# Input and latent outputs laid out in memory by token group, one row per partition and transfer

### What is the reference?

```python
a = rms_norm(h, g_pre_mix)
z = a @ w_in
c_q, c_kv, k_r, q_g, k_g, v_g, g_lr, r_g = jnp.split(z, idx, axis=-1)
...
c_kv = rms_norm(c_kv, g_kv)          # latents, 512 per token, an output
k_r = apply_rope(k_r, cos, sin)      # rotary key, 64 per token, an output
```

### What does the change do?

x is stored in memory by group, then partition, then feature block and token, so that a transfer reads one contiguous row per partition: 8 KB instead of four pieces of 2 KB for a group of 512 tokens, 1 KB instead of four pieces of 256 bytes for the 64 tokens. The outputs of the latents are laid out in the same way (8 KB rows, 1 KB for the 64 tokens), and those of the rotary keys as one row of 1 KB per partition instead of four of 256 bytes. The host's side permutes the arrays to match. The bytes of each transfer, the number of transfers, their order, their queue and every wait stay as they are, and so do all computing instructions.

```diff
-    xT_nat = din("xT_nat", [16, 128, NNAT])
+    x_nat = din("x_nat", [4, 128, 8192])
+    x_smp = din("x_smp", [128, 1024])
...
-    ckv_out = dout("ckv_out", [512, NNAT])
-    kr_out = dout("kr_out", [NNAT, 64])
+    ckv_out = dout("ckv_out", [4, 128, 2048])
+    ckvs_out = dout("ckvs_out", [128, 256])
+    kr_out = dout("kr_out", [128, 1024])
+    krs_out = dout("krs_out", [64, 64])
...
-                sp.dma_start(out=XC[n % 7].v(slice(None), slice(0, GW[g])), in_=xT_nat[kg * 4:kg * 4 + 4, :, GS[g]].rearrange("k p t -> p k t")).then_inc(*sig(f"ld_x{n % 8}", gi, 16))
+                sp.dma_start(out=XC[n % 7].v(slice(None), slice(0, GW[g])), in_=(x_nat[g] if g < 4 else x_smp)[:, kg * 4 * GW[g]:(kg + 1) * 4 * GW[g]].rearrange("p (k t) -> p k t", k=4)).then_inc(*sig(f"ld_x{n % 8}", gi, 16))
...
-                    sp.dma_start(out=kr_out[GS[g], :].rearrange("(s p) c -> p s c", p=128), in_=KRA.v()).then_inc(*sig("st_kr", gi, 16))
+                    sp.dma_start(out=kr_out[:, g * 256:(g + 1) * 256].rearrange("p (s c) -> p s c", c=64), in_=KRA.v()).then_inc(*sig("st_kr", gi, 16))
                 else:
-                    sp.dma_start(out=kr_out[GS[g], :], in_=KRA.v(0, p=slice(0, 64))).then_inc(*sig("st_kr", gi, 16))
+                    sp.dma_start(out=krs_out, in_=KRA.v(0, p=slice(0, 64))).then_inc(*sig("st_kr", gi, 16))
                 sp.wait_ge(*at("d_ko", (gi, 3)))
-                sp.dma_start(out=ckv_out.rearrange("(m p) t -> p m t", p=128)[:, :, GS[g]], in_=KO[gi % 2].v(slice(None), slice(0, GW[g]))).then_inc(*sig(f"st_ckv{gi % 2}", gi, 16))
+                sp.dma_start(out=(ckv_out[g] if g < 4 else ckvs_out).rearrange("p (m t) -> p m t", m=4), in_=KO[gi % 2].v(slice(None), slice(0, GW[g]))).then_inc(*sig(f"st_ckv{gi % 2}", gi, 16))
```

More of the change, by code:

```diff
@@ L2004, in _prep_inputs @@
         slots = xp[b] if p else np.concatenate([np.zeros((128, D), np.float32), xp[b][:1920]], axis=0)
-        m["xT_nat"] = f32(np.concatenate([slots, xs_c], axis=0).T.reshape(16, 128, NNAT))
+        m["x_nat"] = f32(slots.reshape(4, 512, 16, 128).transpose(0, 3, 2, 1).reshape(4, 128, 8192))
+        m["x_smp"] = f32(xs_c.reshape(64, 16, 128).transpose(2, 1, 0).reshape(128, 1024))
         xo = np.concatenate([xp[b].reshape(16, 128, D)[own].reshape(1024, D), xs_c], axis=0)
@@ L2047 @@
         y_s[4 * c:4 * c + 4] = yo[1024:1088].reshape(4, 16, D)
-        ck = np.asarray(r["ckv_out"]).T
-        kr = np.asarray(r["kr_out"])
+        ck = np.asarray(r["ckv_out"]).reshape(4, 128, 4, 512).transpose(0, 3, 2, 1).reshape(2048, 512)
+        cks = np.asarray(r["ckvs_out"]).reshape(128, 4, 64).transpose(2, 1, 0).reshape(64, 512)
+        kr = np.asarray(r["kr_out"]).reshape(128, 16, 64).transpose(1, 0, 2).reshape(2048, 64)
+        krs = np.asarray(r["krs_out"])
         if p == 1:
@@ L2053 @@
             gl_p[0, b] = np.asarray(r["gp_out"])
-        ckv_s[0, 4 * c:4 * c + 4] = ck[2048:2112].reshape(4, 16, 512)
-        kr_s[0, 4 * c:4 * c + 4] = kr[2048:2112].reshape(4, 16, 64)
+        ckv_s[0, 4 * c:4 * c + 4] = cks.reshape(4, 16, 512)
+        kr_s[0, 4 * c:4 * c + 4] = krs.reshape(4, 16, 64)
         gl_s[0, 4 * c:4 * c + 4] = np.asarray(r["gs_out"])
```

### Where does the old version spend its time?

The page is one execution under the profiler, slowest core; times in us unless marked ns, Lnnn a source line. Parts: engine busy times, 40 slices in busy tenths (PEclk is TensorE's granted clock), DMA queues, the critical chain, the costliest instruction groups (busy, mean ns, idle before and its releaser), DMA issues.

```text
span 2303.4 us, 38442 instructions; the slowest of 8 cores (2285.9 to 2303.4 us)
## 1 busy us (share of the span) xinstructions
PE 2048.0 (89%) x13896; PEld 1233.1 (54%) x13896; DVE 903.5 (39%) x1854; ACT 643.0 (28%) x1346; POOL 107.0 (5%) x189
## 2 busy tenths in 40 slices
PE   4869889999777787696789999999999999999599
PEld 2436444444544454464446666666666666666355
DVE  3767533332455555425562222222222100002663
ACT  3545323323444344344440111011011111111321
POOL 0000000001000101000000000000000000001000
PEclk9989999999999999898889999999999999999899
DMA  9573173466485656545447555433443334335551
GB/s 226 157 140 70 37 119 56 74 102 101 64 123 84 101 91 99 111 134 140 117 116 134 113 108 108 90 69 70 74 74 72 64 76 77 76 63 147 156 131 68
DMA packets 94152, 232.14 MB, mean 101 GB/s; under 512 B 11792, under 2 KB 57872, under 8 KB 84496
## 3 DMA queue, kind: packets, MB, share of 16 engines
q0 software_dynamic: 43792, 157.53, 39.8%
q1 hardware_dynamic: 50176, 72.16, 10.5%
HBM read 352.43 MB, written 43.14 MB: 172 GB/s over the span
## 4 chain that ended last, share of the span: by engine, by line
PE 73%; DVE 8%; DMA 7%; issue 7%; ACT 4%; DVEq 1%; ACTq 0%; SPq 0%
PE ps L1663 47%; PE ps L383 16%; PE ps L1222 8%; PE ps L1314 2%; DMA arena<-xT_nat 1%; DMA ckv_out<-arena 1%; DMA gp_out<-arena 1%; DMA arena<-xT_own 1%; DMA arena<-h_d 1%; DVE arena L1468 1%; DVE arena L1843 1%; DVE arena L1887 1%; DVE arena L1424 1%; ACT arena L1752 1%; DVE arena L1417 0%
## 5 line engine op out<-in xcount | busy, mean ns | idle before, releaser
L1663 PE MATMUL ps<-arena 128*128 128x364 bf16 (+1 forms) x7986 | 1254.5, 319 | 78.7 <-DVE arena L1853 28.9
L1663 PEld LDWEIGHTS ps<-arena 128*128 128x128 bf16 x7986 | 782.6, 98 | 550.4 <-issue 99.8
L383 PE MATMUL ps<-arena 128*128 128x512 bf16 (+8 forms) x2972 | 484.0, 325 | 63.6 <-DVE arena L845 25.7
L383 PEld LDWEIGHTS ps<-arena 128*128 128x128 bf16 (+3 forms) x2972 | 251.5, 105 | 288.0 <-issue 106.3
L1222 PE MATMUL ps<-arena 128*128 128x128 bf16 (+3 forms) x2044 | 260.1, 280 | 24.7 <-DVE arena L1468 17.9
L1876 DVE TENSOR_TENSOR arena<-ps,arena 128x364 f32<-128x364 f32 (+1 forms) x132 | 70.6, 535 | 430.4 <-PE ps L1663 429.9
L1776 ACT ACTIVATE arena<-arena 128x364 f32<-128x364 f32 (+1 forms) x132 | 67.0, 507 | 540.9 <-DVE arena L1876 540.9
L1222 PEld LDWEIGHTS ps<-arena 128*128 128x128 bf16 x2044 | 146.8, 101 | 99.2 <-issue 37.4
L1372 ACT ACTIVATE arena<-ps,arena 128x1024 bf16<-128x1024 f32 (+4 forms) x116 | 104.7, 905 | 162.9 <-DVE arena L1419 96.4
L1898 DVE TENSOR_TENSOR arena<-arena 128x364 f32<-128x364 f32 (+1 forms) x45 | 24.1, 536 | 283.9 <-ACT arena L1790 277.3
L1314 PE MATMUL ps<-arena 128*128 128x128 bf16 x704 | 60.2, 225 | 55.7 <-ACT arena L1372 16.7
(11 more groups left out here) (151 smaller groups left out, 1089.8 us busy)
## 6 DMA issues: line engine op xcount, KB each, us to landing
arena<-w_gu_p POOLq DMA_DIRECT2D x44, 1024.0 KB, 8.6
arena<-w_down_p POOLq DMA_DIRECT2D x16, 1408.0 KB, 9.9
arena<-xT_nat SPq DMA_DIRECT2D x16, 1024.0 KB, 7.1
arena<-c_ckvT POOLq DMA_DIRECT2D x16, 1024.0 KB, 17.4
arena<-c_ckv POOLq DMA_DIRECT2D x16, 1024.0 KB, 12.0
wple_d<-w_ple_p POOLq DMA_DIRECT2D x16, 576.0 KB, 10.7
arena<-wple_d POOLq DMA_DIRECT2D x16, 576.0 KB, 8.9
wo_d<-w_out_p POOLq DMA_DIRECT2D x16, 512.0 KB, 5.8
```

What stands on the lines that cost most here:

```text
L383: return pe.matmul(out, lhsT=lhsT, rhs=rhs, start=start, stop=stop, skip_group_check=True)
L1663: return pe.matmul(out, lhsT=lhsT, rhs=rhs, start=start, stop=stop, skip_group_check=True)
```

### How fast was the old version?

| what | us |
|---|---|
| time, median of 3 runs (lowest to highest) | 2300.01 (2299.43 to 2311.14) |
| the profiled execution's own time | 2305.14 |
| its span on the slowest core, core 3 (all cores 2285.9 to 2303.4) | 2303.4 |
| TensorE busy in the span | 2048.0 (89%) |
| granted clock of core 3, mean over the span; in the stretch 150 to 175 us | 0.966; 0.73 |
| load of `Wkv`: start to landing | 2.7 + 17.7 |
| load of `Wk`: start to landing | 125.7 + 17.7 |
| load of `Wgq`: start to landing | 139.9 + 20.2 |
| last latent products of `gi` 4 end (TensorE) | 153.5 |
| first long run of TensorE after the first stage | from 173.53 |

### Faster or slower?

The kernel needs nearly the same time, 0.24% less.

| | before | after |
|---|---|---|
| time, median of 21 runs each, us | 2303.78 | 2298.41 |
| ratio of the times, 95% interval | | 0.9976 (0.9969 to 0.9984) |
| span of the slowest core, us | 2303.4 (core 3) | 2295.3 (core 6) |
| hardware queue: packets, MB | 50176, 72.16 | 40960, 72.16 |

The change makes the kernel 5.4 us faster, 0.24%. The forecast was 16.5 us (from 2300.01, the median of the first three runs, to 2283.5, range 2274 to 2294), so the direction came out and the size did not: a third of it. A change within 0.5%, which this is, had been given a chance of 0.21.

The account below looks back on a forecast made before the run. TensorE bounds the kernel as a whole, but the first stage's chain twice stands in hardware-queue transfers. Gains of 8.5 us at the start and 8 us at the store of latents, 16.5 together, take 2300 to 2283.5 us, range 2274 to 2294.

Parts of the forecast that it names:

- small packets pay a big packet's turn: While a weight load runs, the two queues alternate by packet, so a small packet costs about 1.75 us on its engine.
- a tenth of what the queue moves alone: First stage, store of latents: 1 MB in 30.89 us is a tenth of the queue's rate alone, so bytes don't explain it.
- the full 11.5 us could not be had: Store of latents: of VectorE's 11.48 us wait only 7 to 9 us gained, as rotary work next needs the key store.
- This term: Store of latents in the first stage: off the chain with 8 packets an engine instead of 32, gaining 8 us.
- expected to land before the eviction: Store of latents, landing at 160.55 before: with 8 packets an engine it should fit between the two weight loads.
- 8.5 us at the start: Loads of x at the kernel's start: the eighth load lands at about 32 instead of 40.8, gaining 8 to 9 us.
- were to fall from 2048 packets to 512: Start: the four x loads of the 64 tokens need a quarter of the packets and land before Wkv's 16 KB packets get going.
- were to land 12 us earlier: Start: the four x loads of the 64 tokens land some 12 us earlier than at 22.9.
- The 11.48 us: VectorE's wait for the store of latents, which lands at 160.55; the prediction's starting figure for the gain there.

### Why was the prediction right in direction and three times too large?

**Main cause of the measured 5.4 us: one wait.** Before, VectorE and ScalarE waited for the store of the latents of the group two before, when they came to evict the last group: for VectorE 8.8 to 11.5 us on five of the eight cores, nothing on the other three. That store ran beside the loads of the weights Wk and Wgq. With its rows of 8 KB the wait fell to 3.9 us at most. Put back alone, with x and the rotary keys left in the new layout, the latents' old layout brought the wait back (9.3 to 12.2 us on seven cores), and the ratio to the kernel before was 1.0004 (0.9979 to 1.0028), where the change had 0.9976 (0.9969 to 0.9984). With nothing of the layouts changed and only that wait taken away by a third buffer, the kernel took 0.9983 (0.9969 to 0.9998) of the time.

Each of these profiles is of one execution, and how many cores wait changes from one to the next, but together they are clear. In the three kernels that store the latents in pieces of 2 KB and have two buffers, 15 of 24 cores waited 8.8 to 12.2 us; in the four that store rows of 8 KB, none of 32 waited over 4.7. And what is gained here is kept: from the start of the gated-attention keys' products to the end it took 2122.4 to 2126.0 us in the mean of the cores, in all eight kernels.

How much of the gain is that of x is open. x alone gave 0.9992 (0.9983 to 1.0002) and the latents alone 0.9986 (0.9966 to 1.0006), which time doesn't tell apart.

**Right: small packets pay a big packet's turn.** The prediction said that the two queues alternate by packet while a weight load runs, so that a store in 2 KB pieces pays a 16 KB packet's turn for each, about 1.75 us. From 126 to 140 us the hardware queue got 77 packets through in both kernels, 0.02 MB in the old layout and 0.08 MB in the new, beside 127 and 125 packets of 16 KB; 14 us on 16 engines over 127 packets is 1.76 us each (the stretch from 145 to 150 us that the prediction cites gives 1.86). What the prediction left out is that these 77 were the rotary keys' packets: their store was ahead in the same queue, and the latents moved only in the gap between the two weight loads and after it. The turns themselves are in the counts of the traces. On core 3 of the kernel before, 53 packets of 16 KB passed from 8 to 14 us beside 52 of the hardware queue, and 82 beside 77 from 131 to 140; from 127 to 131, right after the key store was started, 38 passed beside none. In a kernel where the loads of the 64 tokens' x had rows of 1 KB on both sides, 62 packets of 16 KB passed from 8 to 14 us beside 61 of 1 KB. The prediction's other figure, a tenth of what the queue moves alone, holds for the store of latents: its 1024 KB in 30.89 us are 34 GB/s, and from 30 to 40 us, with no packet of a weight load, the same core moved 2.97 MB on the hardware queue, 297 GB/s.

**Right: the full 11.5 us could not be had.** The prediction said that the rotary work would next stand behind the key store of the group before. It did: 4.20 us on the slowest core, with that store (14.65 us) on the chain in the place of the store of latents. With a second key buffer the products started at 161.8 instead of 164.2 in the mean of the cores, and the ratio was 0.9964 (0.9951 to 0.9976). This term was put at 8 us and measured 6.2 between the slowest cores of the two traces. The store of latents, expected to land before the eviction, still held it up by 3.9 us, until 152.0. But the key store landed only at 160.16, and the rotary work stood behind that: it was the key store that set this term.

**Wrong, and the step that failed: 8.5 us at the start.** The prediction took the loads of x to land so much earlier that the first products would start 8.5 us sooner. It measured 1.0 us between the slowest cores of the two traces (2.0 in the mean of the cores, 48.6 to 46.6). Two of its links broke.

- The four loads of the 64 tokens were to fall from 2048 packets to 512. They did not fall. The memory side became one row of 1 KB a partition, but the buffer's side stayed four pieces of 256 bytes, one at the head of each block of 512. The hardware queue's packets fell by 9216 = 16 x 384 for the large x loads, 4 x 384 for the large stores of latents and 4 x 384 for those of the rotary keys; nothing is left for the 64 tokens. The diff showed this: the load's destination is `slice(0, GW[g])` of a buffer 512 wide. By the profile, from 4 to 6 us:

```profile
q1 hardware_dynamic: 871, 0.22, 48.6%
```

  0.22 MB in 871 packets is still about 250 bytes each, as before (849 packets, 0.21 MB).

- They were to land 12 us earlier, and the eighth x load at 32 instead of 40.8. With buffers without gaps for them the packets did fall, by exactly 1536, and the four loads still landed at 23.0 us, since the 1 KB packets too went one for one with those of the weights Wkv. The eighth x load landed at 39.65 with the change. The bytes ahead of it set that time: from 30 to 40 us of the changed kernel the engines stood at

```profile
q1 hardware_dynamic: 612, 3.39, 99.6%
```

  where the kernel before had, in the same stretch,

```profile
q1 hardware_dynamic: 1435, 2.97, 98.2%
```

  The engines were full either way. In these 10 us they moved 14% more with rows of 8 KB than with rows of 2 KB, and the eighth load, started 0.9 us later, took 9.85 us instead of 11.89. That is the size of what the longer rows gave, not 9 us. With the packed buffers the ratio was 0.9980 (0.9970 to 0.9990), which shows no gain over the change. The prediction had counted the same bytes and had still taken 8 to 9 us off.

**Wrong too: one core's row was taken for all.** The 11.48 us were read on the slowest core of one execution. Three of the eight cores did not have the wait at all, on the others it was 8.8 to 11.5, and the time is that of whichever core ends last. The core that began the keys' products last before (core 0, 175.95) ended 4.1 us ahead of core 3 (2299.3 against 2303.4). From that start to the end a core took between 2116.4 us (core 0 after) and 2130.2 us (core 5 after), a spread wider than the whole effect. The profiled execution of the kernel before was also longer than the usual one: its eight spans have a mean of 2295.3 us, where the 38 later runs of that kernel behind the ratios had 2293.2; for the changed kernel it is 2289.1 in the profile and 2291.0 over the 19 runs behind its ratio. So the traces show more gain than the runs do. The two traces' slowest cores are 8.1 us apart, the medians 5.4.

### What carries over to other kernels?

When a store or load shares the DMA engines with casting weight loads in large rows, count its packets per engine and the turns (here about 1.76 us each), not its bytes; but first see whether the engines are full of bytes anyway, because then longer rows give little (here 3.39 MB instead of 2.97 in 10 us). Ask also what stands ahead of it in its own queue (here the rotary keys: 77 of their packets and none of the latents' from 126 to 140 us). Look at both sides of a transfer: with one row on the memory side alone the loads of the 64 tokens kept their 2048 packets, with one row in the buffer as well they had 512, and the packet count on the page of the profile showed it at once (40960 and 39424). Where the layout only shortens a wait for a buffer, another buffer can give nearly the same (here 0.9983 against 0.9976), and the next wait behind it should be priced before the gain is; read such a wait on all cores and, where it comes and goes, in more than one execution.

### What did the runs show of the hardware?

- Packets of 1 KB of the hardware queue beside a weight load were no faster through than packets of 256 bytes: 77 in 14 us either way, from 126 to 140 us. Four times as many bytes went, but 16 KB packets of the other queue kept 97% of the engines' time.
- With the engines full (98 to 100%), the hardware queue moved 2.97 MB in 10 us in rows of 2 KB and 3.39 MB in rows of 8 KB, from 30 to 40 us.
- The gap between two weight loads did most of the store's work: in the 5 us from 140 to 145 the hardware queue moved 0.99 MB before and 0.95 MB after, on the slowest cores.
- In that gap the cores of one execution were not equally fast, with the engines full on each and packets of 2 KB: core 7 moved 0.41 MB from 141 to 142 us (share 105.1%), core 3 only 0.18 MB from 143 to 144 (107.2%). Core 7 was through with its store before Wgq's packets came and had no wait, and core 3 waited 11.5 us. The packets left over after the gap so decide whether a core waits; why the speed differed between the cores is open.
